# Expert rows of the list stages: second-table rows of a segment's last tile only, in a one-layer streaming encoder

## The chip, the cores and the metric

One core of one Trainium2 chip runs the whole layer for a prompt of 1024 frames and a running stream of 64 frames. The metric is the device time of one launch in microseconds (us), less is better.

## What is computed

The parts of the reference that matter here are the expert lookup (PEER) of every token, and what stands ahead of it.

```python
h = _layer_norm(x, ...)                               # 1088 tokens of 1024 floats
m = concat(RWKV7_group(h @ w_in), DiffAttn_group(h @ w_in)) @ w_out
h = _layer_norm(ALPHA * h + m)
# _peer, in blocks of 128 tokens:
q = (xb @ wq).reshape(128, 8, 2, 128)
s1, i1 = top_k(q[:, :, 0] . subkeys[:, 0], 16); s2, i2 = top_k(q[:, :, 1] . subkeys[:, 1], 16)
top, sel = top_k(s1[:, None] + s2[None, :], 16)       # 16 of 256 pairs for each of 8 heads
idx = i1 * 128 + i2 at sel; gate = softmax(top)
u = u_tab[idx]                                        # 128 rows of 1024 floats for each token
act = gelu(u . x)
v = v_tab[idx]                                        # 128 rows of 1024 floats for each token
h = _layer_norm(ALPHA * h + sum(gate * act * v))
```

Both tables have 16,384 rows of 4 KB. Each token reads 128 rows of the first and 128 of the second.

## The kernel before, in words

The tokens are cut into five **segments**: four of 256 prompt tokens (0 to 3) and one of the 64 tokens of the stream (4). A segment has **tiles** of 128 tokens; the tiles are numbered through, 0 to 7 for the prompt and 8 for the stream. A segment goes through **stages** in this order (`main_steps`): embed, then for each of four pairs of heads (0 to 3) rwkv, levels and chunks, with the attention of a pair woven between their cuts (`merged`), then project, norm, query, and one **list stage** (`topk`) for each tile. The query stage finds the 16 best keys of each head on VectorE (`best`), the list stage turns them into the list of 128 row numbers of each token (`idx`) and its gates. Segment 0 alone does project to topk tile by tile.

Beside these stages the rows of the tables are fetched and used. GpSimd issues every fetch as an indirect DMA (L757, 128 rows of 4 KB, one for each partition). Four of them are a **piece**.

- A **u piece** (`u_piece`, u_part) brings first-table rows of four of the 128 slots of all tokens of a tile. VectorE takes the dot product of each row with the token (L1461). A piece has two steps of two dot products each. Its ring, `ring_u`, has 8 rows, room for two pieces: GpSimd waits for `u_used` before it reuses a half.
- A **v piece** (`v_piece`, v_part) brings the 128 second-table rows of four tokens. TensorE multiplies them by the weights of these tokens (L1114, the weights lie on a diagonal of `spread_w`) and sums into `pacc`. A piece has two steps, one for each half of the 1024 columns. `ring_v` has room for two pieces too: GpSimd waits for `v_summed`.

So a tile of 128 tokens has 64 u steps and 64 v steps, and the tile of the stream 32 and 32. A **round** g holds the u steps of tile g and the v steps of tile g-1. It begins with `open` and ends with `close`. At `close` VectorE waits for all v steps of the round, adds `pacc` to the token (L1479), ScalarE applies gelu to the dots (L848), VectorE multiplies by the gates (L1486), and then normalizes the finished tile (L1426 to L1434). At `open` TensorE transposes the weights (L1126), ScalarE copies them and spreads the first two blocks (L823, L825), and only then may v steps of tile g-1 run. At `open` GpSimd also waits for the list of tile g (`idx_ready`). In the last rounds `ring_u` serves v pieces as well.

One list, made by `plan()` ahead of the launch, sets the order of all of this, and TensorE, VectorE, ScalarE and GpSimd each go through it in that order: a cut of a stage (`mix`), a u step, a v step, `open`, `close`. `spread` deals the u and v steps of a round over the cuts, in proportion to the shares in `BUDGET`, first number for u and second for v. The two rounds of a segment's tiles run beside the rest of that segment and the following one: round 2s beside the first half of segment s+1 and round 2s+1 beside the second half, up to and with its list stages, since the list of tile 2s+2 has to be there before round 2s+2 opens. Rounds 8 and 9 have no stage beside them (`alternate`).

The source passages that this rests on:

```python
BUDGET = {"embed": (0.065, 0.09), "pair": (0.67 / NJ, 0.54 / NJ), "project": (0.135, 0.055), "query": (0.085, 0.13), "topk": (0.045, 0.185)}
due_u = bool(left_u) and n_u - len(left_u) < round(sum_u * n_u)
due_v = bool(left_v) and n_v - len(left_v) < round(sum_v * n_v)
if before is not None:
    pool.wait_ge(S["v_summed"], before + 1)
```

The weights of the stages (sets of 1 to 1.5 MB), the input frames and the caches come over the queue of SyncE. It loads two sets ahead; at `keys_found`, when VectorE has the last key of a segment, it fetches a set, the input frames and the gain and bias of the next segment.

## Time and profile before

| | |
|---|---|
| median of 3 runs | 4333.65 us (4324.25 to 4346.85) |
| the profiled execution | 4320.37 us, span 4318.2 us |
| PE, DVE, POOL, ACT busy | 68%, 58%, 54%, 15% of the span |
| moved | 1330.61 MB, 308 GB/s over the span |
| of it by GpSimd's queue | 1145.45 MB |
| granted TensorE clock, mean | 0.807 |

PE is TensorE's matmul, DVE VectorE, ACT ScalarE and POOL GpSimd. The launch begins with segment 0, which has no rows to fetch until 402 us. After that, fetches run to the end. Busy shares are means over stages with different limits, so the stages have to be read one by one. The time of a stage can be read from where its first instruction stands on VectorE: L1669 begins a list stage, the first L1461 behind L1434 follows a segment's first embed tile.

### The profile page before, as it was taken

Reading aid. Unit: us, or ns where it says so; the run is one execution under the profiler, and the core shown is the slowest. Engines: PE = TensorE matmul, PEld = TensorE weight load, DVE = VectorE, ACT = ScalarE, POOL = GpSimd, SP = SyncE. Lnnn points to the kernel's source line nnn. Section 1 sums busy time; section 2 is a strip of 40 time slices with the busy share of each in tenths; the row PEclk is TensorE's granted clock in tenths of the full one; section 3 lists DMA queues with packets and bytes.
Section 4 is the critical chain, followed back from the end, with each engine's and each line's share of the span. In section 5 each row is a group of like instructions: output and inputs, shape, how many; then the busy total and the mean of one; then the engine's idle time right before and its main releaser. Section 6 shows DMA issues by size and latency. Waiting matters only on the chain.

```text
span 4318.2 us, 49152 instructions
## 1 busy us (share of the span) xinstructions
PE 2927.1 (68%) x18591; PEld 1589.8 (37%) x18591; DVE 2500.4 (58%) x5849; ACT 662.7 (15%) x1879; POOL 2313.6 (54%) x2194
## 2 busy tenths in 40 slices
PE   7886376777757777668568776777555555486676
PEld 5666354445414444345024333453112221231011
DVE  3438877665965555658756556569545455583311
ACT  3331122220002222101012112100011111000000
POOL 0001255555466655674656565564566566667665
PEclk9988667887879887779878887788777676778798
DMA  3125588789789987898888887898899889999997
GB/s 117 67 80 218 208 295 291 289 306 362 297 344 346 347 321 262 329 380 314 338 327 329 326 317 285 305 392 295 321 378 367 326 338 368 368 362 372 366 370 299
DMA packets 372965, 1330.61 MB, mean 308 GB/s; under 512 B 40348, under 2 KB 75576, under 8 KB 361592
## 3 DMA queue, kind: packets, MB, share of 16 engines
q0 software_dynamic: 314576, 1145.45, 70.4%
q1 hardware_dynamic: 58152, 182.02, 11.3%
q8 instruction: 147, 2.41, 0.2%
q14 instruction: 90, 0.74, 0.0%
HBM read 1315.76 MB, written 11.29 MB: 307 GB/s over the span
## 4 chain that ended last, share of the span: by engine, by line
PE 26%; DVE 20%; POOL 16%; issue 15%; DMA 10%; another core or an unknown queue 9%; ACT 3%; ACTq 0%; SPq 0%; DVEq 0%; POOLq 0%; PEldq 0%
POOL ring_u L757 8%; POOL ring_v L757 8%; PE pm L1075 6%; PE pacc L1114 6%; PE pm L1089 6%; DMA ring_u<-in_peer_u,idx 5%; DVE ring_u L1461 5%; DMA ring_v<-in_peer_v,idx_t 4%; PE pm L1094 2%; DVE arena L1719 1%; DVE arena L1720 1%; DVE arena L1722 1%; PE pm L1320 1%; DVE arena L1721 1%
## 5 line engine op out<-in xcount | busy, mean ns | idle before, releaser
L757 POOL DMA_INDIRECT ring_u<-in_peer_u,idx x1088 | 1169.4, 1075 | 1285.1 <-DVE dots L1461 579.8
L1461 DVE CUSTOM_DVE_ANT_0 ring_u<-ring_u,h 128x1024 f32<-128x1024 f32 x1088 | 1295.8, 1224 | 605.2 <-DMA ring_u<-in_peer_u,idx 506.9
L757 POOL DMA_INDIRECT ring_v<-in_peer_v,idx_t x1032 | 1083.7, 1050 | 669.5 <-PE pacc L1114 324.8
L1114 PE MATMUL pacc<-ring_v,spread_w 128*32 128x512 f32 x4128 | 1077.8, 744 | 513.7 <-DMA ring_v<-in_peer_v,idx_t 414.5
L1114 PEld LDWEIGHTS pacc<-ring_v,spread_w 128*32 128x32 f32 x4128 | 172.4, 121 | 1150.2 <-DMA ring_v<-in_peer_v,idx_t 804.1
L1075 PE MATMUL pm<-hT,wts 128*128 128x256 f32 (+2 forms) x2656 | 539.6, 362 | 14.7 <-DMA wts<-in_sets 5.4
L1089 PE MATMUL pm<-arena 64*64 64x64 f32 (+1 forms) x6256 | 362.0, 256 | 232.2 <-issue 107.4
L1075 PEld LDWEIGHTS pm<-hT,wts 128*128 128x128 f32 x2656 | 459.8, 207 | 133.1 <-issue 71.7
L1089 PEld LDWEIGHTS pm<-arena 64*64 64x64 f32 x6256 | 289.6, 157 | 387.2 <-issue 213.6
L1075 PE MATMUL pm<-wts,hT 128*128 128x384 f32 (+1 forms) x576 | 203.7, 509 | 4.9 <-DMA wts<-in_sets 4.9
L1075 PE MATMUL pm<-wts,mixT 128*128 128x128 f32 (+1 forms) x1152 | 161.7, 293 | 34.6 <-issue 25.1
L1075 PEld LDWEIGHTS pm<-wts,mixT 128*128 128x128 f32 (+1 forms) x1152 | 149.0, 201 | 57.2 <-issue 54.0
L1479 DVE SCALAR_TENSOR_TENSOR h<-h,pacc 128x1024 f32<-128x1024 f32 (+1 forms) x9 | 11.0, 1221 | 246.2 <-remote 135.3
L1075 PEld LDWEIGHTS pm<-wts,hT 128*128 128x128 f32 (+1 forms) x576 | 109.6, 193 | 96.0 <-issue 38.5
L1094 PE MATMUL pm<-arena,block_in 128*128 128x256 f32 (+1 forms) x360 | 119.4, 453 | 36.3 <-issue 20.4
L1617 DVE MEMSET pm<- 64x64 f32 (+1 forms) x48 | 6.2, 130 | 214.1 <-PE pm L1306 145.9
L1718 DVE MAX8 arena<-arena 128x8 f32<-128x128 f32 (+3 forms) x216 | 62.2, 288 | 76.1 <-ACT arena L1039 63.8
L1083 PE MATMUL pm<-block_in,arena 128*128 128x128 f32 (+1 forms) x72 | 15.0, 381 | 119.8 <-DVE arena L1434 119.8
L1320 PE MATMUL pm<-arena 128*128 128x128 f32 (+2 forms) x328 | 71.1, 388 | 29.1 <-ACT arena L996 21.8
L1461 DVE DVE_READ_ACCUMULATOR2_ANT dots<- 128x1 f32 x1088 | 89.1, 82 | 0.0
L1094 PEld LDWEIGHTS pm<-arena,block_in 128*128 128x128 f32 x360 | 68.6, 226 | 53.9 <-issue 23.2
L1306 PE MATMUL pm<-arena 64*128 64x512 f32 (+4 forms) x224 | 82.7, 548 | 0.0
(233 smaller groups left out, 2773.2 us busy)
## 6 DMA issues: line engine op xcount, KB each, us to landing
wts<-in_sets SPq DMA_DIRECT2D x82, 1536.0 KB
ring_u<-in_peer_u,idx POOLq DMA_INDIRECT x1088
ring_v<-in_peer_v,idx_t POOLq DMA_INDIRECT x1032
wts<-in_sets SPq DMA_DIRECT2D x11, 1024.0 KB
arena<-in_subkeys SPq DMA_DIRECT2D x5, 1024.0 KB
arena<-in_x_prompt SPq DMA_DIRECT2D x8, 512.0 KB
out<-arena SPq DMA_DIRECT2D x64, 64.0 KB
out<-h POOLq DMA_DIRECT2D x8, 512.0 KB
```

Of the source, the lines that this page charges most:

```text
L757: pool.indirect_dma_start(out=out, out_offset=None, in_=table, in_offset=bass.IndirectOffsetOnAxis(ap=index.bitcast(U32), axis=0)).then_in ...
L1075: x = pe.matmul(out, lhs(k), rhs(k), start=(k == 0), stop=(k == KT - 1 and not more))
L1089: x = pe.matmul(pm[h, bank, col:col + width], lhs[h], rhs[h], start=start, stop=stop, skip_group_check=True)
L1094: pe.matmul(pm[:, bank, 0:w], ident[:, :], old.rearrange("p c n -> p (c n)")[:, 0:w], start=True, stop=False, skip_group_check=True)
L1114: x = pe.matmul(pacc[out, c, :], spread_w[:, blocks % 2, quad, place % EIGHTH, :], row[:, c * 512:(c + 1) * 512], start=(place == 0), stop ...
L1306: x = pe.matmul(pm[0:r, bank, 0:m], qT[hc, sl(s, t)], keysT[hc, n:n + m], start=True, stop=True)
L1320: x = pe.matmul(pm[0:r, 4, 0:P], attT[0:m, b, 0:r], vals[0:m, b, :], start=(b == 0), stop=(b == nb - 1))
L1461: x = v.tensor_tensor_reduce(ring_u[:, row, :], ring_u[:, row, :], h1[:, g % 4, :], 1.0, 0.0, ALU.mult, ALU.add, dots[:, slot:slot + 1])
L1718: tl.link(v.max(values[:, 0:8], x))
L1719: tl.link(v.max_index(places[:, 0:8], values[:, 0:8], x))
L1720: tl.link(v.match_replace(work, values[:, 0:8], x, LOW))
L1721: tl.link(v.max(values[:, 8:16], work))
```

## The change

1. The list stages of segments 1, 2 and 3 (their last six cuts each, `lists`) are taken out of the cuts over which the two rounds of the segment before are dealt. The two rounds spread all their u and v steps over what is left, so the second of them closes behind the query stage.
2. Beside the list stages stand v steps of the round that follows: behind `open` of it, half (`AHEAD`) of the v steps of the last tile whose dot products have just ended, 32 of 64, and no u step.
3. The wait for the list of a tile moves from `open` to a new mark, `list`, which stands behind the list stages. That round then deals its 64 u steps and the other 32 v steps over the rest.

The list stages of segment 0 and of segment 4 stay as they were, and rounds 7 to 9 too. Nothing is added or removed on any engine: the same steps stand in another order.

```diff
+AHEAD = 0.5
...
-def spread(g, mixes):
-
-    left_u = [(q, part) for q in range(u_pieces(g)) for part in range(2)] if g < len(TILES) else []
-    left_v = [(q, c) for q in range(v_pieces(g - 1)) for c in range(2)] if g > 0 else []
+def u_steps(g):
+    return [(q, part) for q in range(u_pieces(g)) for part in range(2)]
+
+
+def v_steps(g):
+    return [(q, c) for q in range(v_pieces(g)) for c in range(2)] if g >= 0 else []
+
+
+def spread(g, left_u, left_v, mixes):
+
+    left_u, left_v = list(left_u), list(left_v)
     n_u, n_v = len(left_u), len(left_v)
-    order = [("open", g, None)]
+    order = []
...
     order = [("mix", None, x[0]) for x in merged(SEGMENTS[0])]
+    begun = 0
     for s in SEGMENTS[:-1]:
-        mixes = closed(s, 1) + merged(SEGMENTS[s.n + 1])
-        rounds = range(s.first_tile, s.first_tile + s.tiles)
+        after, behind = SEGMENTS[s.n + 1], s.first_tile + s.tiles
+        mixes = closed(s, 1) + merged(after)
+        lists = mixes[len(mixes) - sum(len(cuts("topk", after, t)) for t in range(after.tiles)):] if not after.sample else []
+        mixes = mixes[:len(mixes) - len(lists)]
+        rounds = range(s.first_tile, behind)
...
-            order += spread(g, mixes[at:end])
-            at = end
+            order += ([] if begun else [("open", g, None)]) + [("list", g, None)]
+            order += spread(g, u_steps(g), v_steps(g - 1)[begun:], mixes[at:end]) + [("close", g, None)]
+            at, begun = end, 0
+        if lists:
+            begun = 2 * int(AHEAD * v_pieces(behind - 1))
+            order += [("open", behind, None)] + spread(behind, [], v_steps(behind - 1)[:begun], lists)
...
             for kind, g, arg in order:
-                if kind == "open" and g < len(TILES):
+                if kind == "list":
                     seg, t = TILES[g]
                     pool.wait_ge(S["idx_ready"], g + 1)
```

Counted from `plan()`, the u and v steps that stand in each stretch (u + v = all):

| stretch | before | changed |
|---|---|---|
| segment 0 from its second norm, and segment 1 up to and with its query | 123 + 46 = 169 | 128 + 64 = 192 |
| lists of segment 1 | 5 + 18 = 23 | 0 + 32 = 32 |
| segment 2, and likewise 3: embed to rwkv of pair 2 | 54 + 56 = 110 | 62 + 31 = 93 |
| levels of pair 2 to norm | 56 + 34 = 90 | 55 + 44 = 99 |
| query | 12 + 16 = 28 | 11 + 21 = 32 |
| lists of segment 2, and likewise 3 | 6 + 22 = 28 | 0 + 32 = 32 |
| segment 4, round 6 | 64 + 64 = 128 | 64 + 32 = 96 |
| segment 4 from round 7, rounds 8 and 9 | 96 + 160 = 256 | as before |

On TensorE, at the end of the query stage of segment 2 and up to the first tile of embed of segment 3; L1370 are scores of the queries, L1126 (L1142 in the changed kernel) the transposed weights at `open`, L1083 (L1099) the transposes of an embed tile. Before:

```order
L1114 MATMUL pacc<-ring_v,spread_w 32x512 x4
L1370 MATMUL pm<-arena 128x128 x2
L1114 MATMUL pacc<-ring_v,spread_w 32x512 x96
L1126 MATMUL pacc<-block_in,wgt 128x128
L1083 MATMUL pm<-block_in,arena 128x128 x8
L1114 MATMUL pacc<-ring_v,spread_w 32x512 x16
```

Changed:

```order
L1130 MATMUL pacc<-ring_v,spread_w 32x512 x8
L1386 MATMUL pm<-arena 128x128 x2
L1130 MATMUL pacc<-ring_v,spread_w 32x512 x8
L1142 MATMUL pacc<-block_in,wgt 128x128
L1130 MATMUL pacc<-ring_v,spread_w 32x512 x128
L1099 MATMUL pm<-block_in,arena 128x128 x8
L1130 MATMUL pacc<-ring_v,spread_w 32x512 x8
```

The weights of the segment's last tile are now transposed ahead of the list stages, and 128 matmuls (32 steps) of that tile stand between them and the next segment's first transposes.

On GpSimd's queue, the same place: the u and v fetches up to the first u piece of the next round. Before (the last u piece and the v piece behind it already belong to round 4):

```order
L757 DMA ring_u<-in_peer_u,idx 128x1024 x4
L757 DMA ring_v<-in_peer_v,idx_t 128x1024 x12
L757 DMA ring_u<-in_peer_u,idx 128x1024 x4
L757 DMA ring_v<-in_peer_v,idx_t 128x1024 x16
L757 DMA ring_u<-in_peer_u,idx 128x1024 x4
L757 DMA ring_v<-in_peer_v,idx_t 128x1024 x16
L757 DMA ring_u<-in_peer_u,idx 128x1024 x4
```

Changed:

```order
L773 DMA ring_u<-in_peer_u,idx 128x1024 x4
L773 DMA ring_v<-in_peer_v,idx_t 128x1024 x28
L805 DMA out<-h 128x1024
L773 DMA ring_v<-in_peer_v,idx_t 128x1024 x44
L773 DMA ring_u<-in_peer_u,idx 128x1024 x4
L773 DMA ring_v<-in_peer_v,idx_t 128x1024 x8
```

Between the last u piece of tile 3 and the first of tile 4 there are now 72 v fetches in a row, 18 pieces: two of tile 2 and 16 of tile 3, with the store of a finished tile among them.

On VectorE, where round 3 closes. Before, behind the last instructions of the second list and the last dot products:

```order
L1708 TENSOR_TENSOR gates<-arena 128x8x16
L1461 ISA ring_u,dots<-ring_u,h 128x1024
L1461 ISA dots 128x1
L1461 ISA ring_u,dots<-ring_u,h 128x1024
L1461 ISA dots 128x1
L1479 SCALAR_TENSOR_TENSOR h<-h,pacc 128x1024
L1486 TENSOR_TENSOR wgt<-dots,gates 128x128
L1426 BN_STATS st<-h 128x6 x2
```

Changed, behind the last key of the query stage and ahead of the first list (L1685):

```order
L1738 MAX_INDEX arena<-arena 128x8
L1495 SCALAR_TENSOR_TENSOR h<-h,pacc 128x1024
L1502 TENSOR_TENSOR wgt<-dots,gates 128x128
L1442 BN_STATS st<-h 128x6 x2
L1443 BN_AGGR mv<-st 128x2
L1445 RECIPROCAL sd<-sd 128x1
L1446 TENSOR_SCALAR h<-h,mv,sd 128x1024
L1449 TENSOR_TENSOR h<-h,ln 128x1024
L1450 TENSOR_TENSOR h<-h,ln 128x1024
L1685 CAST arena<-arena 128x8x32
```

The close stands ahead of the lists, and VectorE has no dot product from there to embed.

## Rows read from the trace of the kernel before

**Rows 1.** The page: busy time of the engines, and GpSimd's queue.

```profile
PE 2927.1 (68%) x18591; PEld 1589.8 (37%) x18591; DVE 2500.4 (58%) x5849; ACT 662.7 (15%) x1879; POOL 2313.6 (54%) x2194
...
q0 software_dynamic: 314576, 1145.45, 70.4%
```

**Rows 2.** Windows by stage: from:to, us, then each engine's busy, PEclk, DMA share, GB/s.

```profile
500.00:737.00 237.00, 155.24 (x1208) 113.15 (x1208) 188.66 (x351) 60.73 (x165) 129.08 (x106) 0.72 0.75 269
737.00:1061.00 324.00, 236.30 (x1827) 150.15 (x1831) 192.51 (x356) 61.35 (x174) 189.72 (x174) 0.81 0.87 328
1061.00:1169.00 108.00, 87.74 (x443) 60.06 (x436) 87.85 (x369) 12.08 (x34) 45.41 (x47) 0.91 0.72 273
2080.00:2172.00 92.00, 46.52 (x146) 7.93 (x146) 62.62 (x137) 5.14 (x12) 53.36 (x53) 0.79 0.92 351
2172.00:2555.00 383.00, 288.21 (x1938) 152.06 (x1940) 214.74 (x405) 76.60 (x205) 232.32 (x221) 0.84 0.88 333
2555.00:2890.00 335.00, 231.13 (x1713) 144.00 (x1708) 200.38 (x350) 57.26 (x148) 194.19 (x180) 0.78 0.84 317
2890.00:3018.00 128.00, 99.23 (x473) 60.82 (x471) 107.92 (x443) 12.92 (x37) 61.56 (x64) 0.89 0.85 314
3109.00:3516.00 407.00, 241.28 (x1239) 97.79 (x1239) 194.73 (x405) 53.12 (x181) 260.38 (x250) 0.73 0.92 350
3941.00:4136.00 195.00, 115.91 (x309) 19.01 (x308) 80.69 (x130) 3.85 (x7) 136.99 (x138) 0.80 0.97 374
```

**Rows 3.** The page's costliest groups: the dot product, x count, busy, mean ns, idle before.

```profile
L1461 DVE CUSTOM_DVE_ANT_0 ring_u<-ring_u,h 128x1024 f32<-128x1024 f32 x1088 | 1295.8, 1224 | 605.2 <-DMA ring_u<-in_peer_u,idx 506.9
```

**Rows 4.** Timeline of DVE, lists to embed, segments 1, 2, 3: start, us, instruction, [idle before].

```profile
1181.06 0.73 DVE L1669 CAST arena<-arena 128x256 bf16<-128x256 uint32 x1
...
1245.86 1.23 DVE L1461 CUSTOM_DVE_ANT_0 ring_u<-ring_u,h 128x1024 f32<-128x1024 f32 x1
...
2080.05 0.73 DVE L1669 CAST arena<-arena 128x256 bf16<-128x256 uint32 x1
...
2131.17 0.39 DVE L1708 TENSOR_TENSOR gates<-arena 128x128 f32<-128x128 f32 x1
2131.74 1.23 DVE L1461 CUSTOM_DVE_ANT_0 ring_u<-ring_u,h 128x1024 f32<-128x1024 f32 x1 [0.18 <-DVE gates L1708]
...
2158.90 1.22 DVE L1479 SCALAR_TENSOR_TENSOR h<-h,pacc 128x1024 f32<-128x1024 f32 x1 [24.78 <-remote]
2160.16 0.29 DVE L1486 TENSOR_TENSOR wgt<-dots,gates 128x128 f32<-128x128 f32 x1
...
2171.89 1.22 DVE L1461 CUSTOM_DVE_ANT_0 ring_u<-ring_u,h 128x1024 f32<-128x1024 f32 x1
...
3015.57 0.73 DVE L1669 CAST arena<-arena 128x256 bf16<-128x256 uint32 x1
...
3109.37 1.22 DVE L1461 CUSTOM_DVE_ANT_0 ring_u<-ring_u,h 128x1024 f32<-128x1024 f32 x1
```

**Rows 5.** Timeline around that close: ScalarE's last spread, TensorE's next v steps.

```profile
2163.37 0.26 ACT L825 ACTIVATE spread_w<-wgt_t 128x32 f32<-128x32 f32 x1
...
2173.87 5.57 PE L1114 MATMUL pacc<-ring_v,spread_w 128*32 128x512 f32 x32
```

**Rows 6.** Timeline of POOL in these lists: first fetch of pieces 25 and 27, 28 and 30.

```profile
2091.41 0.93 POOL L757 DMA_INDIRECT ring_v<-in_peer_v,idx_t  x1 [0.30 <-issue]
...
2104.39 0.93 POOL L757 DMA_INDIRECT ring_v<-in_peer_v,idx_t  x1 [2.89 <-PE pacc L1114]
...
2114.33 0.94 POOL L757 DMA_INDIRECT ring_v<-in_peer_v,idx_t  x1 [0.30 <-issue]
...
2136.39 0.93 POOL L757 DMA_INDIRECT ring_v<-in_peer_v,idx_t  x1 [7.36 <-PE pacc L1114]
```

**Rows 7.** L757 alone, 2080 to 2134: ns min/median/max of a fetch's issue.

```profile
L757 POOL DMA_INDIRECT ring_v<-in_peer_v,idx_t x25: 932/938/1989, 2078.9 to 2128.1; - x25
L757 POOL DMA_INDIRECT ring_u<-in_peer_u,idx x8: 933/937/1132, 2086.3 to 2113.1; - x8
```

More of the change, by code:

```diff
@@ L244, in spread @@
     assert not left_u and not left_v
-    return order + [("close", g, None)]
+    return order
 def alternate(g):
-    us = [("u", g, (q, part)) for q in range(u_pieces(g)) for part in range(2)] if g < len(TILES) else []
-    vs = [("v", g - 1, (q, c)) for q in range(v_pieces(g - 1)) for c in range(2)]
+    us = [("u", g, x) for x in u_steps(g)] if g < len(TILES) else []
+    vs = [("v", g - 1, x) for x in v_steps(g - 1)]
     out, n = [], BESIDE if us else 0
@@ L254, in alternate @@
         out += us[i * len(us) // n:(i + 1) * len(us) // n] + vs[2 * i:2 * i + 2]
-    return [("open", g, None)] + out + vs[2 * n:] + [("close", g, None)]
+    return [("open", g, None)] + ([("list", g, None)] if us else []) + out + vs[2 * n:] + [("close", g, None)]
 def ring_homes():
@@ L1469, in extra @@
             def extra(kind, g):
-                if kind == "open" and g < len(TILES):
+                if kind == "list":
                     if folds(g) > 1:
```

## The prediction

> **What bounds the kernel now.** I read the page first, for the shares. No engine is full: PE 68%, DVE 58%, POOL 54% [rows 1]. So I cut the span into stages with the windows. There the DMA share stands out: 0.97 in round 8, where no stage runs beside the rows, and 374 GB/s; 0.92 in round 6 (3109 to 3516); 0.88 and 0.84 in the two halves of segment 3; but 0.75 in the part of segment 1 that has only u steps and 0.72 in its query stage [rows 2]. The fetches are what fills the time after 402 us, and a stage costs more than its bytes where VectorE is the slower one. The query stage is such a place: VectorE is busy 107.9 of 128.0 us [rows 2]. GpSimd's queue moved 1145.45 MB [rows 1] in 2176 fetches (272 pieces of each table, four fetches in each), 0.526 MB each; a step stands for two of them, 1.05 MB, and at 374 GB/s for **2.8 us** of DMA time. For VectorE a u step is two dot products of 1224 ns [rows 3], **2.4 us**.
>
> Then the timeline at the end of a segment. From the first instruction of the list stages to the first dot product of the next segment it is 92 us in segment 2, 94 in segment 3 and 65 in segment 1 [rows 4]. Within it VectorE has its lists until 2131.6, then two dot products, then it stands 24.8 us until the last v step is summed, and closes the round in 13 us more [rows 4]. So v steps end last there, and it is this wait that the change moves.
>
> **The sum, part by part.** The numbers of steps are those counted in the section on the change. The base is the profiled execution, 4320.4 us.
>
> *Segment 1 up to its query.* It takes 23 more steps. Five are u steps in a stretch where VectorE is 189 of 237 us busy [rows 2]: 5 x 2.4 = **+12 us**. Of the 18 v steps four fall into the query stage, where the DMA share is 0.72 and VectorE sets the pace: nothing, and 4 x 2.8 if that cover is gone. The other 14 fall where the share is 0.87 [rows 2]; a price between nothing (they fit into idle DMA time) and 2.8 us (DMA is the bound). I take half, 1.4: **+20 us**.
>
> *The list stages of segments 1, 2 and 3.* VectorE's work there is no longer the limit: 51.5 us from 2080.05 to the end of L1708, of which five u steps in it are 12, leaves 39. What ends the stage is TensorE's 32 v steps, 16 pieces through a ring of two. Nothing else is between them, and embed stands behind them on TensorE. The close costs TensorE little now: from L1479 to the last spread took 4.7 us [rows 4, 5]. The first two pieces are in the ring by then and took 5.6 us (32 records, four steps) [rows 5], and the first half is free after 3. The remaining 14 pieces are seven turns of the ring. A turn is the time from the first fetch of a piece to the first fetch of the next but one: 13.0 us between 2091.41 and 2104.39, where no u piece came between; but 22.1 us between 2114.33 and 2136.39 [rows 6], when SyncE loaded the next segment's weights and frames at `keys_found`. I take 13.0, and 8 us once for that load (9 us more on one half of the ring, less on the other). So 5 + 3 + 7 x 13.0 + 8 = **107 us**. Against 65, 92 and 94 that is +42, +15, +13: **+70 us**. For segments 2 and 3 a u step leaves the query stage ahead, 2 x 2.4: **-5 us**. Their query stages take five more v steps each, at nothing, since VectorE is busy 84% of it [rows 2].
>
> What is queued behind: VectorE's first dot products of embed wait for u rows that GpSimd issues only behind the 16 v pieces, so VectorE stands for some 107 - 39 - 13 = 55 us in each stage (13 for the close with its norm and embed's first norm, as between 2158.90 and 2171.89 [rows 4]), where it now stands for 24.8 us. GpSimd's wait for the list, now behind these v pieces, ends long before it is reached and costs nothing. The store of a finished tile moves to the fifth v piece of the list stage; its tile is normalized by then.
>
> *First halves of segments 2 and 3.* 17 steps fewer, 25 v steps less and 8 u steps more. The DMA share is 0.88 and VectorE is busy 215 of 383 us [rows 2], so DMA sets most of the pace, and the eight u steps fit (234 of some 340 us). The saving is between 1.4 us a step (the chain of a stage is as long as its rows) and 3.5 us (383 us / 110 steps). I take 2.5, near to 2.8 x 0.88: 2 x 17 x 2.5 = **-85 us**.
>
> *Second halves, without the query.* Nine steps more where the share is 0.84 [rows 2]: between 0 and 2.8, I take 2.0: 2 x 9 x 2.0 = **+36 us**.
>
> *Segment 4, round 6.* 32 v steps fewer, since their half of tile 5 has gone beside segment 3's lists. 407 us for 128 steps at a share of 0.92 [rows 2], 3.2 us a step and the fullest stage with mixing. Again 2.5, as VectorE's 64 u steps stay: **-80 us**, between -45 and -102.
>
> Sum: 12 + 20 + 70 - 5 - 85 + 36 - 80 = **-32 us**, which gives 4288 for the profiled execution. The median of the runs stands 13.3 us above that execution, so I forecast **4302 us**. In short: bytes are moved out of the crowded segment 4 and into segment 1, which has idle DMA, and the price is three list stages that are slower.
>
> **The rule that speaks against it.** Fetches issued while VectorE works on lists take longer at times: of 33 in 2080 to 2134 the median is 0.94 us, the longest 1.99 [rows 7]. The Trainium skill, page "SBUF — State Buffer", section "Who interferes with whom", says that a VectorE operation in a two-port mode (copy, cast, tensor_scalar) shuts GpSimd out of the port with which it writes descriptors, for the whole instruction. By that, more fetches beside the lists would mean more such delays; with the median where it is, the trace shows it for single fetches alone.
>
> **Rivals.**
>
> 1. *The ring paces the list stage slower than 13 us a turn.* The place is GpSimd's wait for `v_summed` in the 16 pieces; nobody else has a fetch in flight, so each half waits for its rows, its eight matmul groups and the next issue in series. Against it: 13.0 us seen at the same place; for it: 22.1 us seen two pieces later [rows 6]. There are 7 x 3 = 21 turns. The gain is gone from 1.5 us more a turn, and it is slower by over 0.5% from 2.5 us more. At 17 us: +84, a result of 4386. Chance 0.13.
> 2. *The freed stages don't shrink.* Rwkv, levels and chunks are chains over TensorE, ScalarE and VectorE. If these are nearly as long as the rows beside them, a step taken out gives 1.4 us: -48 and -45 in place of -85 and -80, the sum +40, a result of 4374. For it: DMA shares below 0.9; against it: 0.92 in round 6. Chance 0.12.
> 3. *Moved steps cost the same where they go as where they leave.* At 2.3 us for each v step in or out: 12 + 32 + 70 - 5 - 78 + 41 - 74 = -2, a result of 4332. Chance 0.25.
> 4. *Lists delay fetches.* If each fetch beside VectorE's 39 us of lists took the longest 1.99 us and 0.30 between, the eight of a turn take 18.3 us, 5.3 more in two turns of each stage: +32, a result of 4334. This is what the rule named above would make. The median in rows 7 speaks against it. Chance 0.05.
>
> That the steps don't move as said is excluded by the order of the instructions.
>
> **Chances and range.** About 0.5% (22 us) is what a measurement of this kernel can tell from no change. Faster by more than that is my forecast, together with the case that round 6 and the first halves give back 3.2 us a step (4256): 0.45. Within it: rivals 3 and 4, 0.30. Slower: rivals 1 and 2, 0.25. The likeliest case alone spans 4256 to 4312. For 8 in 10 the range goes from 4245 (that best case, and the 14 v steps of segment 1 nearly free) to 4378, past rival 2 and short of rival 1 at 17 us.
>
> **What would show it.** Right: from L1685, the first list instruction, to the first dot product of the next segment about 107 us in all three places; turns of 13 us there; DVE idle some 55 us ahead of that dot product; L1495 without a long wait; round 6 some 80 us shorter; query stages as long as before; DMA share below 0.8 nowhere but in segment 1. Wrong: turns of 15 us or more, a first half of segment 3 over 360 us, round 6 over 360 us, or a query stage that is longer than 135 us.

## The result: half a per cent slower

The changed kernel takes 4337.02 us (median of 42 runs, 4305.73 to 4368.59) where the kernel before took 4319.90 beside it (42 runs): a ratio of **1.0048, 95% interval 1.0030 to 1.0065**. (Here and below the ratio is the estimate that belongs to the interval; the quotient of the two medians can differ from it, here 1.0040.) The forecast was 4302 us, faster. The measured time lies inside the range, but on the other side of no change. The profiled executions differ by 27.0 us in span (4345.2 against 4318.2), at a granted clock of 0.805 against 0.807, so the clock explains little of it.

The page of the changed kernel first: busy times, GpSimd's queue, and the group of the v fetches, whose last column is the idle time of GpSimd ahead of them and what ended most of it.

```profile
PE 2967.3 (68%) x18591; PEld 1615.4 (37%) x18591; DVE 2501.5 (58%) x5849; ACT 667.6 (15%) x1884; POOL 2318.4 (53%) x2194
...
q0 software_dynamic: 314576, 1145.45, 70.5%
...
L773 POOL DMA_INDIRECT ring_v<-in_peer_v,idx_t x1032 | 1087.5, 1054 | 829.5 <-PE pacc L1130 503.4
```

The work is the same [rows 1], to the byte. What grew is how long GpSimd stands ahead of a v fetch: 829.5 us, of which 503.4 for TensorE to free a half of `ring_v`; before, the same group had 669.5 and 324.8. Ahead of a u fetch it stands less: 1148.5 us against 1285.1, so ahead of both kinds together 1978 against 1955 us. The 23 us more are about what the kernel lost.

The windows by stage (from:to, us, each engine's busy time with its count, PEclk, DMA share, GB/s), to be laid beside [rows 2]:

```profile
500.00:735.00 235.00, 129.38 (x1004) 95.58 (x1004) 190.37 (x351) 51.61 (x138) 122.84 (x108) 0.73 0.76 274
...
735.00:1119.00 384.00, 279.42 (x2168) 164.55 (x2168) 208.53 (x384) 71.43 (x201) 229.79 (x210) 0.83 0.86 323
1119.00:1234.00 115.00, 79.04 (x430) 56.08 (x428) 99.03 (x423) 13.04 (x34) 45.31 (x47) 0.87 0.75 283
1234.00:1350.00 116.00, 74.99 (x258) 13.11 (x259) 47.79 (x111) 5.35 (x13) 66.48 (x70) 0.90 0.89 331
...
2179.00:2294.00 115.00, 74.53 (x257) 13.07 (x257) 47.23 (x110) 5.34 (x13) 64.92 (x68) 0.90 0.88 329
2294.00:2650.00 356.00, 257.09 (x1766) 147.22 (x1766) 234.79 (x439) 76.11 (x203) 211.32 (x187) 0.81 0.85 313
...
2985.00:3118.00 133.00, 104.15 (x504) 64.76 (x500) 105.68 (x434) 14.08 (x36) 66.89 (x68) 0.90 0.86 321
3118.00:3239.00 121.00, 75.10 (x258) 13.18 (x259) 47.94 (x114) 5.47 (x14) 67.76 (x71) 0.87 0.88 320
3239.00:3549.00 310.00, 198.58 (x991) 103.15 (x993) 193.74 (x405) 52.48 (x182) 204.70 (x182) 0.65 0.92 350
```

The list stage of segment 2 ran at 351 GB/s before [rows 2]; with 16 v pieces and no u piece it runs at 329 (what part of this is the ring is looked at below). Round 6 (the last line) has the same 350 GB/s as before and is shorter by what was taken out of it. The part of segment 1 that had idle DMA (500 to 735) moves 274 GB/s where it moved 269.

From such marks on VectorE's timeline (first instruction of the lists or, in the changed order, the close ahead of them; first dot product of the next segment; and so on) the account of the whole change is:

| stretch | before | changed | difference | forecast |
|---|---|---|---|---|
| start to the lists of segment 1 | 1181.1 | 1233.7 | +52.6 | +32 |
| three list stages | 64.8, 91.8, 93.8 | 116.2, 115.4, 120.4 | +101.6 | +70 |
| first halves, segments 2 and 3 | 378.9, 383.9 | 358.9, 355.9 | -48.0 | -85 |
| second halves | 324.7, 331.9 | 339.9, 335.0 | +18.3 | +36 |
| queries | 130.6, 127.9 | 130.3, 133.3 | +5.1 | -5 |
| segment 4, round 6 | 406.9 | 309.9 | -97.0 | -80 |
| the rest | 801.8 | 796.4 | -5.4 | 0 |
| sum | | | +27 | -32 |

Executions of the same order differ in such stretches by more than one would like. Nine of the kernels here, the changed one among them, have the changed order and two halves for u pieces up to the first close ahead of lists, and it stands at 1230.6 to 1258.1 us in them (mean 1242); the order of before was profiled three times up to there (before, e4, e12) and gave 1181.1 to 1191.1 (mean 1187). So the first line is sound (+54 between the means), terms of 5 us say nothing, and a difference of 20 us between two single traces doesn't either.

**One list stage up close.** VectorE in segment 2, from the close to the first dot product of segment 3 (start, us, instruction, idle before in brackets); it answers to [rows 4].

```profile
2178.87 1.22 DVE L1495 SCALAR_TENSOR_TENSOR h<-h,pacc 128x1024 f32<-128x1024 f32 x1
...
2224.73 0.39 DVE L1724 TENSOR_TENSOR gates<-arena 128x128 f32<-128x128 f32 x1
...
2287.23 1.42 DVE L1442 BATCH_NORM_STATS2 arena<-arena 128x6 f32<-128x512 f32 x2 [62.11 <-PEq L559]
...
2294.26 1.23 DVE L1477 CUSTOM_DVE_ANT_0 ring_u<-ring_u,h 128x1024 f32<-128x1024 f32 x1
```

L1495 has no wait, as foretold: the 24.8 us of [rows 4] are gone. Behind the lists VectorE now stands **62.1 us**, from the end of the second list to the first norm of embed; `PEq L559` is the barrier at a segment's end (`leave`), which TensorE signals behind its last v step. On TensorE (the last v steps of the round that closes, the transposed weights at `open`, the first four v steps of the next, the last, the first transposes of embed):

```profile
2154.20 1.90 PE L1130 MATMUL pacc<-ring_v,spread_w 128*32 128x512 f32 x10 [0.23 <-DMA ring_v<-in_peer_v,idx_t]
2180.57 0.45 PE L1142 MATMUL pacc<-block_in,wgt 128*128 128x128 f32 x1 [24.46 <-DVE wgt L1502]
2183.29 5.37 PE L1130 MATMUL pacc<-ring_v,spread_w 128*32 128x512 f32 x32 [2.28 <-ACT spread_w L841]
...
2284.86 1.91 PE L1130 MATMUL pacc<-ring_v,spread_w 128*32 128x512 f32 x10 [0.24 <-DMA ring_v<-in_peer_v,idx_t]
...
2294.37 1.94 PE L1099 MATMUL pm<-block_in,arena 128*128 128x128 f32 x8 [7.60 <-issue]
```

The wait has changed sides. Before, VectorE stood 24.8 us at the close for TensorE's last v step, and TensorE then only 6.8 us for the new weights. Now TensorE has ended the round's v steps at 2156.1, while VectorE is still busy with the keys of the query stage, and stands **24.5 us** until the close gives it weights. Over the whole kernel TensorE's waits for these weights (`wgt`) grew from 24.8 to 108.6 us. The forecast had no such wait.

From 2178.87 to the end of the last v step it is 107.9 us, against the 107 of the forecast. Then come 7.5 us that it left out: the first norm of embed now begins behind the v steps. On GpSimd (first fetches of list pieces 2, 9, 10 and 11, ahead of them the last fetch of piece 1):

```profile
2160.11 0.93 POOL L773 DMA_INDIRECT ring_v<-in_peer_v,idx_t  x1 [0.30 <-issue]
2187.22 0.94 POOL L773 DMA_INDIRECT ring_v<-in_peer_v,idx_t  x1 [26.19 <-PE pacc L1130]
...
2237.22 0.94 POOL L773 DMA_INDIRECT ring_v<-in_peer_v,idx_t  x1 [0.41 <-PE pacc L1130]
...
2244.29 0.94 POOL L773 DMA_INDIRECT ring_v<-in_peer_v,idx_t  x1 [2.41 <-PE pacc L1130]
...
2250.32 0.93 POOL L773 DMA_INDIRECT ring_v<-in_peer_v,idx_t  x1 [1.36 <-PE pacc L1130]
```

The turn of the ring shown is 13.1 us (2237.22 to 2250.32), the longest of the ordinary ones, which took 11.9 to 13.1; the two turns beside the loads at `keys_found` are longer, 20.5 and 20.3. What the forecast did not speak of stands between the first two lines: both halves are full at 2161, TensorE can free none before the close, no u piece is allowed to follow, and GpSimd issues nothing for **26.2 us**. At the other two places it is 35.4 us (segment 1) and 24.1 (segment 3). The windows of the standstill and of the turns behind it:

```profile
2161.00:2187.00 26.00, 4.16 (x21) 1.32 (x25) 23.95 (x78) 4.23 (x9) 0.04 (x1) 0.50 0.14 51
2187.00:2275.00 88.00, 61.33 (x209) 10.30 (x202) 35.16 (x93) 1.13 (x4) 50.41 (x54) 0.94 0.94 346
```

The queues move 51 GB/s in the first and 346 in the second, and VectorE is busy 24 of the 26 us. The waits of the list stage (engine, what waits, for what: us in total, times, longest):

```profile
PEld pacc L1130 <- DMA ring_v<-in_peer_v,idx_t: 74.3, 54, 3.7
...
DVE arena L1442 <- PEq L559: 62.1, 1, 62.1
...
POOL ring_v L773 <- PE pacc L1130: 51.0, 12, 26.2
```

TensorE waits for rows all the time and GpSimd for halves, and VectorE has nothing to do behind its lists. With the DMA share at 0.94 while the ring turns, the rows in flight can be only part of the bound; how large a part is what e1 and e11 try.

### The profile page after: what moved, and what is told of

The parts are those of the page before. It is cut to its first block, busy times and chain, and to the rows that moved or that the text cites. A ratio compares the mean times of both kernels' runs of the same rounds, so it can differ in the third digit from the quotient of the medians.

```text
span 4345.2 us, 49139 instructions
## 1 busy us (share of the span) xinstructions
PE 2967.3 (68%) x18591; PEld 1615.4 (37%) x18591; DVE 2501.5 (58%) x5849; ACT 667.6 (15%) x1884; POOL 2318.4 (53%) x2194
## 4 chain that ended last, share of the span: by engine, by line
PE 25%; DVE 21%; POOL 19%; DMA 13%; issue 12%; another core or an unknown queue 6%; ACT 3%; PEldq 0%; ACTq 0%; DVEq 0%; SPq 0%; PEld 0%; POOLq 0%
POOL ring_u L773 10%; POOL ring_v L773 9%; DMA ring_v<-in_peer_v,idx_t 8%; PE pm L1091 7%; PE pacc L1130 6%; DVE ring_u L1477 6%; PE pm L1105 5%; DMA ring_u<-in_peer_u,idx 5%; PE pm L1110 2%; DVE arena L1735 2%; DVE arena L1738 2%; DVE arena L1736 1%; DVE arena L1737 1%; PE pm L1336 1%
## 5 line engine op out<-in xcount | busy, mean ns | idle before, releaser
L773 POOL DMA_INDIRECT ring_u<-in_peer_u,idx x1088 | 1170.5, 1076 | 1148.5 <-DVE dots L1477 429.4
L773 POOL DMA_INDIRECT ring_v<-in_peer_v,idx_t x1032 | 1087.5, 1054 | 829.5 <-PE pacc L1130 503.4
L1130 PE MATMUL pacc<-ring_v,spread_w 128*32 128x512 f32 x4128 | 1092.0, 736 | 445.9 <-DMA ring_v<-in_peer_v,idx_t 368.6
L1091 PE MATMUL pm<-hT,wts 128*128 128x256 f32 (+2 forms) x2656 | 559.7, 373 | 18.3 <-issue 9.0
L1091 PEld LDWEIGHTS pm<-hT,wts 128*128 128x128 f32 x2656 | 479.6, 217 | 144.1 <-issue 87.1
L1442 DVE BATCH_NORM_STATS2 arena<-arena 128x6 f32<-128x512 f32 (+1 forms) x18 | 12.5, 692 | 199.1 <-PEq L559 191.9
L1495 DVE SCALAR_TENSOR_TENSOR h<-h,pacc 128x1024 f32<-128x1024 f32 (+1 forms) x9 | 11.0, 1220 | 190.9 <-PE pacc L1130 164.1
L1734 DVE MAX8 arena<-arena 128x8 f32<-128x128 f32 (+3 forms) x216 | 62.1, 288 | 78.8 <-ACT arena L1055 71.1
L1099 PE MATMUL pm<-block_in,arena 128*128 128x128 f32 (+1 forms) x72 | 16.7, 413 | 130.2 <-DVE arena L1450 113.9
```

What stands on the lines that cost most here:

```text
L773: pool.indirect_dma_start(out=out, out_offset=None, in_=table, in_offset=bass.IndirectOffsetOnAxis(ap=index.bitcast(U32), axis=0)).then_in ...
L1091: x = pe.matmul(out, lhs(k), rhs(k), start=(k == 0), stop=(k == KT - 1 and not more))
L1130: x = pe.matmul(pacc[out, c, :], spread_w[:, blocks % 2, quad, place % EIGHTH, :], row[:, c * 512:(c + 1) * 512], start=(place == 0), stop ...
L1734: tl.link(v.max(values[:, 0:8], x))
```

## Experiments

In short, what is tried is whether the ring of two is what makes the list stages dear (called theory R below); beside it stand the u steps that were moved ahead, the place of the barrier, and that a v step costs about the same wherever it stands. Ratios are to the kernel before on the same chip, with the 95% interval; e1 to e4, e5 to e8 and e9 to e12 ran together. Stage times are those of one profiled execution each, with the spread given above.

### e1: the 16 pieces beside the lists walk over four halves

`ring_u` is empty there. The table of homes is now made by walking `plan()`, so that each piece, u or v, waits for the last occupant of its own half. This table serves the later experiments too.

```diff
+LIST_HALVES = [0, 1, 2, 3] * 3 + [0, 1, 0, 1]
...
+    for kind, g, arg in plan():
+        if kind not in ("u", "v") or arg[1] != 0:
+            continue
+        if kind == "u":
+            n = u_before(g) + arg[0]
+            half = HALVES + n % 2
+        else:
+            n = pieces_before(g) + arg[0]
+            half = in_lists.get(n, n % 2 if n < wide_from else (n - wide_from) % 4)
         times[half] += 1
-        homes.append((half, times[half], last[half]))
-        last[half] = n
+        homes[kind, n] = (half, times[half], last[half])
+        last[half] = (kind, n)
```

> The changed kernel, with one thing altered: the 16 v pieces of each list stage go through four halves (ring_v and ring_u, which has no u piece there), not two. Theory R (the ring of two sets the list stage: each half waits for its rows, its matmuls and the next issue in series, and GpSimd stands 26 us ahead of the close because both halves are full): four pieces are fetched ahead of the close, turns shrink towards 2.8 us of DMA time a step, and each list stage takes 95 to 100 us from the close to the next segment's first dot product, not 115 to 120. Three times 16 to 20 us: 50 to 60 us faster than the change, 4270 to 4285, about 1% faster than before. Theory S (the list stages are as long as their bytes, and the loss is that the other stages don't give back what is taken out of them): the list stages stay over 110 us, and the whole stays within 15 us of the change, 4325 to 4340.

Measured: 4271.92 us, **0.9899 (0.9867 to 0.9931)**; against the changed kernel's 1.0048 that is 1.5% less, for one table of buffers. The list stages take 102.8, 103.4 and 101.6 us, and the windows of segment 2's lists, of the part of them in which the pieces turn, and of its query stage read:

```profile
2136.00:2239.00 103.00, 66.72 (x257) 12.68 (x257) 47.69 (x110) 5.34 (x13) 60.91 (x63) 0.86 0.91 351
...
2144.00:2227.00 83.00, 62.44 (x240) 11.37 (x232) 35.55 (x92) 1.13 (x4) 53.68 (x56) 0.94 0.96 371
...
2005.00:2136.00 131.00, 103.15 (x504) 63.27 (x496) 105.97 (x435) 13.75 (x36) 76.64 (x76) 0.90 0.94 350
```

329 GB/s has become 351 beside the lists, and 346 has become 371 where the pieces turn. GpSimd shows the other part: it fetches pieces 2 and 3 into `ring_u` ahead of the close, and stands 9.3 us where it stood 26.2.

```profile
2119.47 1.84 POOL L787 DMA_INDIRECT ring_u<-in_peer_v,idx_t  x1 [0.30 <-issue]
...
2130.16 0.95 POOL L787 DMA_INDIRECT ring_u<-in_peer_v,idx_t  x1 [5.12 <-DVE dots L1487]
...
2144.11 0.94 POOL L787 DMA_INDIRECT ring_v<-in_peer_v,idx_t  x1 [9.27 <-PE pacc L1140]
```

R holds in the time of the whole; the list stages are a little longer than the 95 to 100 us that it gave them. Of the other stretches, segment 2's first half is shorter as well (334.5 us against 358.9), which no part of R named. It is not to be put down to the edit: e6 and e11, with the same steps there, took 363.8 and 352.9.

### e2: 11 pieces ahead in place of 16, ring of two

```diff
-AHEAD = 0.5
+AHEAD = 0.34375
```

> The changed kernel with AHEAD = 11/32, so that 22 v steps stand in each list stage (as many as before the change) and 42 in the round behind. Each list stage loses five pieces at 6.35 us, 32 us, 95 us in all. Theory R (v steps in a list stage cost 3.2 us each, and less elsewhere where VectorE or a chain covers them): the ten steps cost 1.5 to 2 us each in the first halves of segments 2 and 3 and 3 us in round 6, 60 to 70 us in all: 25 to 35 us faster than the change, 4302 to 4312. Theory S (a moved step costs the same wherever it stands, as bytes): no difference to the change beyond 10 us, 4327 to 4347.

Measured: 4308.42 us, 0.9981 (0.9951 to 1.0011). The list stages take 85.2, 85.2 and 84.4 us: 31, 30 and 36 us less for ten steps, over 3 us a step. The first halves grow by 22 and 17, round 6 by 43. The intervals of this run and of the change don't overlap: fewer steps beside the lists is better with a ring of two, as R expects.

### e3: the kernel before, only without u steps beside the lists

```diff
-            order += spread(g, mixes[at:end])
+            dealt = list(mixes[at:end])
+            if g == rounds[-1] and not SEGMENTS[s.n + 1].sample:
+                n = sum(len(cuts("topk", SEGMENTS[s.n + 1], t)) for t in range(SEGMENTS[s.n + 1].tiles))
+                dealt[-n:] = [(x[0], 0.0, x[2]) for x in dealt[-n:]]
+            order += spread(g, dealt)
```

> The kernel before with one part of the change alone: the u steps of the list stages of segments 1, 2 and 3 (5, 6, 6) stand ahead of the lists; the v steps of the older tile stay in them and the round closes behind them, as before. VectorE's list work is 39 us instead of 51, but the last v step still ends the round. Theory R: the list stage ends with v steps through the ring of two, 22 steps at 3.2 us and the close of 13 us at its end: 85 us, some 7 us less each, and the u steps ahead of it cost 2.4 us each where VectorE is busy: +12 to +14 each. Sum 0 to +25 us against before. If it is over 10 us faster, the early end of the dot products is itself worth something, and the loss of the change lies in the v steps alone.

Measured: 4310.87 us, 0.9978 (0.9940 to 1.0016): not to be told from the kernel before. But the trace gives the price of a moved u step. Ahead of segment 1's lists it costs +31.5 us for five (1212.6 against 1181.1), and in segments 2 and 3, whose first and second halves and queries grow by 35.6 and 21.6 us for six each, 5.9 and 3.6 us a step. (e4 has the order of before in segment 2 and took 11 us more for that stretch, so the 5.9 may be 4.1.) The list stages give back 11.8, 30.6 and 32.6. The forecast had 2.4 us for such a step, VectorE's own time.

The list stages are where the expectation missed: they take 53.0, 61.2 and 61.2 us, not 85, though 22 v steps stand in the last two and the ring has two halves. In segment 2 TensorE had 109 records of them left (8 a step, so 14 of 22) when VectorE began its lists: with the close behind the lists it had run ahead while VectorE searched keys. A close ahead of the lists does not allow that, and so the 24.5 us and 26.2 us of the changed kernel belong to the place of the close as much as to the ring. No run takes the two apart.

### e4: the change at one of its three places, the lists of segment 3

```diff
-... if not after.sample else []
+... if after.n == 3 else []
```

> The change at the last of its three places alone (the list stages of segment 3, and rounds 4 to 6 around them); segments 1 and 2 as before, but for the u steps of segment 3's rounds. Round 6 has 32 v steps fewer: -97 us as in the trace of the change. Segment 3 takes up these 32: 28 in its stages ahead of the lists (embed to norm +24, query +4) and 4 in its lists. Theory S (a step costs the same everywhere): 24 x 2.8 = +67, lists +27: 0 +- 15 us against before. Theory R (the stages of segment 3 are DMA-bound at 0.84 to 0.88 and have room): 24 x 1.8 = +43, lists +27: 25 us faster than before, 4295.

Measured: 4305.43 us, 0.9976 (0.9941 to 1.0011); 15 us below the kernel before by the medians, between what R and theory S foretold, and not to be told from either. Ahead of segment 3's lists the first half takes 423.8 us (383.9 before), the lists 115.0, round 6 takes 311.1. Segment 1 has exactly the order of the kernel before and took 1190.0 us up to its lists against 1181.1; by these 9 us, e3's 31 may be 23, and by the 27 us over which the changed order spreads there, less again.

### e5 and e6: the barrier's signal ahead of the last v steps, ring of two and of four

VectorE's 62 us end at TensorE's and ScalarE's `leave`, which stand behind the yield at which the v steps of the last cut are run. They go ahead of it:

```diff
-                        yield "second"
                         if j == s.tiles - 1:
                             leave(pe, "pe")
+                        yield "second"
```

> The changed kernel with one edit: TensorE and ScalarE signal that they are through with a segment's stages ahead of the last cut of its last list stage, not behind it. In the trace of the change VectorE stood 62.1 us ahead of the first norm of the next embed and was let go by TensorE's signal, which comes only behind all 32 v steps; then 7 us of norm ran with TensorE idle. Theory B (this barrier is on the path): that norm moves beside the last v pieces, and the way from the close to the first dot product falls from 115 to 120 to 107 to 112 us in each of the three places: 21 to 25 us faster than the change, 4315. Theory N (embed waits for the u rows anyway, which GpSimd issues behind the last v piece): within 6 us of the change, 4337.

> Four halves for the v pieces of the list stages, and the early signal of TensorE and ScalarE. With four halves the v steps ended at 2226.7 and the norm began at 2232.1, the first dot product at 2239.2. Theory B: 12 us less in each place: 36 us faster than with four halves alone, 4236. Theory N: no gain, 4272.

Measured: e5, the changed kernel with it, 4361.41 us, 1.0027 (0.9994 to 1.0060); e6, e1 with it, 4314.59 us, 0.9916 (0.9881 to 0.9951). Both include the value without the edit (1.0048; 0.9899). The first dot product does come 7 to 13 us sooner (list stages of 108.2, 108.4, 108.7 and of 90.2, 90.3, 89.8), and segments 2 and 3 in e5 as a whole (first half to lists) take 948 and 941 us where the changed kernel took 944.4 and 944.6. The rows say why, VectorE in e6 behind the lists of segment 2:

```profile
2262.02 0.69 DVE L1452 BATCH_NORM_STATS2 arena<-arena 128x6 f32<-128x512 f32 x1
...
2278.37 1.23 DVE L1487 CUSTOM_DVE_ANT_0 ring_u<-ring_u,h 128x1024 f32<-128x1024 f32 x1 [10.09 <-DMA ring_u<-in_peer_u,idx]
...
2295.08 0.16 DVE L1455 RECIPROCAL arena<-arena 128x1 f32<-128x1 f32 x1 [12.72 <-issue]
...
2298.64 1.23 DVE L1487 CUSTOM_DVE_ANT_0 ring_u<-ring_u,h 128x1024 f32<-128x1024 f32 x1
```

The norm is done early, and then VectorE waits 10.1 us for u rows, which are fetched behind the v rows. The barrier had been the last releaser of a wait that the rows end anyway. The intervals don't exclude a gain of up to 0.5%; that there is none is what the rows show.

### e7, e8 and e9: how many pieces, with four halves

e7 is e6 with 11 pieces, e8 with 24 (`AHEAD` 0.75), e9 is e1 with 11 pieces (without the early signal).

```diff
-AHEAD = 0.5
-LIST_PIECES = 16
+AHEAD = 0.34375
+LIST_PIECES = 11
-LIST_HALVES = [0, 1, 2, 3] * 3 + [0, 1, 0, 1]
+LIST_HALVES = [0, 1, 2, 3] * 2 + [0, 1, 0]
```

> As the run before, with 11 v pieces in each list stage and not 16. With two halves this cut the list stages by 30 to 36 us each and gave 29 us in all. With four halves the list stage runs at its DMA rate (2.8 us a step), so moving ten steps of each out of it should give less: 0 to 15 us either way around the run before. Theory S (bytes cost the same everywhere) says exactly none.

> The other way: 24 v pieces in each list stage. 16 more steps there at 2.8 us, 45 us each, 134 in all; taken out of the first halves (segments 2 and 3) and round 6, which VectorE then bounds: its u steps and norms keep it busy 232 of 340 us, and round 6 194 of 310. Theory R: the first halves give back 25 us each and round 6 35 us, and 16 steps more fit nowhere else: 30 to 50 us slower than with 16 pieces. Theory S: no difference.

> Four halves for the v pieces of the list stages and 11 pieces in each, not 16, without the early signal. With the early signal this was 0.9866 of before, and 16 pieces 0.9916. If the early signal is worth nothing (four halves with 16 pieces: 0.9899 without it, 0.9916 with it), this gives 0.985 to 0.988. If it is worth its 7 us in each place, 0.991.

Measured: e7 4283.82 us, 0.9866 (0.9812 to 0.9921); e8 4334.96 us, 0.9970 (0.9936 to 1.0003); e9 4301.18 us, 0.9868 (0.9816 to 0.9919). e7 and e9 are equal within 0.5% on each side, the third comparison in which the early signal shows no gain. e7 against e8 prices a v step with 26 moved at each place (25 in the first halves): the list stages go from 62.1, 65.4, 64.0 to 135.0, 134.6, 130.1, **2.7 us a step**; the first halves of segments 2 and 3 give back 50.6 and 48.3, **1.9 a step**; round 6 gives back 77.8, **3.0 a step**. (By the medians e7 is 31 us faster than e6, more than the 15 foretold, though their intervals overlap, and e8 20 us slower, less than the 30 to 50.) So by the traces steps that go past the lists of segments 1 and 2 lose, and those that leave segment 4 win a little.

### e10: e9, and the u pieces of round 0 over four halves as well

In round 0 there is no v piece, so `ring_v` is empty.

```diff
-            half = HALVES + n % 2
+            half = HALVES + n % 2 if g else (n + 2) % 4
...
```

> The run before and the 32 u pieces of round 0 over four halves too: ring_v lies idle until round 1. It tests why segment 1 up to its close grew by 53 us in the change and by 31 us where its u steps alone were moved ahead, when I had put 2.4 us to a u step. Theory Q (the u ring of two couples GpSimd to VectorE: it stood 138 us for dot products in 415 to 735, and then VectorE waits for rows that were issued late): 15 to 30 us faster than the run before. Theory D (VectorE and the chain of the stages are the whole price, rows are in time: VectorE waited for rows only 24 us there): within 8 us.

Measured: **4281.41 us, 0.9807 (0.9756 to 0.9858)**, the fastest of all; e9 beside it had 4301.18, and the intervals overlap, so the step from e9 is not shown. The lists of segment 1 begin at 1230.5 us in place of 1256.1, but that is no measure of it: e1 began them at 1230.6 with the u pieces in two halves. What the trace does show lies in the stretch itself: from 500 to 735 the queues move 299 GB/s where the nine other kernels of this order move 269 to 279, and VectorE is busy 206 us where it is 184 to 194 in those. The waits from 410 to 740 of e9, then from 410 to 730 of e10:

```profile
POOL ring_u L787 <- DVE dots L1487: 129.3, 20, 17.8
```

```profile
POOL ring_v L787 <- DVE dots L1487: 53.8, 5, 15.4
POOL ring_u L787 <- DVE dots L1487: 49.1, 5, 17.8
```

GpSimd's wait for dot products fell from 129 to 103 us (129 to 143 in the nine). So a part of the "idle DMA" in segment 1 was GpSimd without a free half; whether its end shortens the whole is open.

### e11: e1 with four halves for the first four pieces only

```diff
-LIST_HALVES = [0, 1, 2, 3] * 3 + [0, 1, 0, 1]
+LIST_HALVES = [0, 1, 2, 3] + [0, 1] * 6
```

> The changed kernel with 16 v pieces in each list stage, of which only the first four use four halves; the other twelve turn in two. It splits the 65 us that four halves gave: two more pieces fetched ahead of the close (GpSimd stood 26 us there with both halves full), or the turns in series. Two pieces more ahead: 11 us each, 34 us in all, if that is all of the gain beside the turns; 8 turns fewer in series by 1.5 us each give 9 us a place. Expected 30 to 40 us faster than the change: 0.996 to 0.998 of before. If only the depth during the lists counts: 1.003.

Measured: 4348.69 us, 0.9968 (0.9934 to 1.0003), between the changed kernel's 1.0048 and e1's 0.9899. Fetching pieces 2 and 3 ahead of the close brings about half of the gain of four halves, the faster turns the other half; the intervals allow a quarter to four fifths.

### e12: e9 with segment 1 left as before

```diff
-... if not after.sample else []
+... if after.n in (2, 3) else []
```

> As the first run of this set, but with segment 1 and its lists as before the change, so in two of the three places. Segment 4 gives up 22 v steps at 3.0 us (66 us), and segment 2, not segment 1, has to take them. If segment 1 with its idle DMA is the better place for them (share 0.75 to 0.87 against 0.88): 10 to 20 us slower than with three places, 0.990. If its u steps, moved ahead of the lists, cost what they did in the run with the dot products alone (31 us for five, less 12 in the lists), segment 1 is no bargain: equal or up to 10 us faster, 0.984 to 0.987.

Measured: 4292.58 us, 0.9862 (0.9806 to 0.9917), equal to e9. Segment 1 up to its lists takes 1191.1 us and its lists 64.1, but segment 2's first half 436.8 (380.4 in e9). No gain is to be seen from the 22 v steps beside segment 1's lists.

## Why the prediction was wrong

**The step that failed is the price of the moved steps.** The forecast took 2.5 us a step back from where they left, and charged nothing to 1.4 us for each of the 18 v steps that went into segment 1, as into idle DMA time, and 2.4 for its five u steps. Up to the first dot product of segment 2 the changed kernel has 32 v steps more (its u steps are only moved), and takes 104 us longer: 3.25 us a step (2.95 to 3.4 when e5 and e4, which have the same two orders up to there, stand in). Round 6 has 32 v steps fewer and is 97 us shorter: 3.0 a step. What left the crowded segment was paid in full where it went. That is rival 3, and it had a chance of 0.25; its 4332 us is 5 us from the result, but by luck: its price of 2.3 a step is too low at both ends, and it kept the list stages at +70. A second term was missing altogether: with the close ahead of the lists TensorE waits 24.5 us for VectorE, and GpSimd 26.2 us for TensorE.

None of the four signs of being wrong came (turns 11.9 to 13.1, segment 3's first half 355.9 us, round 6 309.9, query stages 130.3 and 133.3), and yet the sign was wrong: they watched single stages, and not segment 1 up to its lists nor the list stages as a whole. Point by point:

- *Segment 1 ahead of its lists*, +52.6 for +32. The u term was mis-sized: 2.4 us a step forecast, 4.5 to 6.3 by e3 (23 to 31 us for five), one trace in a stretch that spreads over 27 us elsewhere. e3 and the changed kernel differ in the 18 v steps alone there: 1233.7 - 1212.6 = 21 us, and 20 was foreseen (with the same spread). A likely reason is the ring and not VectorE's time: from 409 to 736 GpSimd waited 140.3 us for a half of `ring_u` before (137.9 in the changed kernel), and two more halves (e10) brought 299 GB/s there. The DMA share of 0.75 meant at least in part "no buffer", not "room".
- *The list stages*, +101.6 for +70. The 107 us were right to the end of the last v step (107.9), and so were the 8 us of load; that the number fits to 1 us is in part luck, since six turns took 4 us less than foreseen (81.9 with the load, not 86) and the last one 5 more (17.7, not 13). Missing were the 7 us of embed's norm behind it, and all that stands ahead of the close. Four halves are worth 1.5% of the kernel (e1), and about half of that is what is fetched ahead of the close (e11). Of the norm's 7 us e5, e6 and e7 with e9 show no gain when it is done earlier.
- *First halves*, -48 for -85. Here 25 v steps left and eight u steps came. The -48 is rival 2's number for them, 1.4 us a step, but its reason (chains nearly as long as the rows) need not be the right one. At the 1.9 us a v step of e7 and e8, the 25 are worth 48 in each half, 96 in both; what came back was 48, so the eight u steps cost some 24 us a half, 3 us each. e4 points the same way: in its segment 3 eight u steps and six v steps more cost 40 us, which leaves 3.6 for a u step. "The eight u steps fit" is thus the part that was wrong. In the changed kernel's first half of segment 3 GpSimd waits 76.2 us for dot products to free a half of `ring_u` (38.0 before) and 12.6 for v steps (54.8 before). That split is worked out from two pairs of traces and not from a run of its own.
- *Second halves*, +18 for +36, and *round 6*, -97 for -80: mis-sized in the kernel's favour, the latter near the "best case" of 3.2 a step (3.0). *Query stages*: as forecast, within the spread.
- *Rival 1* (turns above 13) did not come, but e1 shows that its place was the right one to look at: the same turns with four halves are faster. *Rival 2* did not come in round 6, which gave 3.0 a step; for the first halves see above.
- *Rival 4*: of the 20 v fetches issued while VectorE worked on these lists (2186 to 2225) the median issue was 0.940 us and the longest 1.382; all that is over 0.94 adds up to 1 us. Delays of single fetches, as in [rows 7], and no longer turns from them: the rule of the Trainium skill ("SBUF — State Buffer", "Who interferes with whom") was at work in single fetches at most, and this trace shows no cost above that 1 us.

What ties this together is argued and not shown for each stretch: three terms that the forecast held apart, u steps by VectorE's time, v steps by DMA share, turns of the ring, hang on one thing, when a half comes free. Runs show it for the list stages (e1, e11) and, in rate only, for segment 1 (e10).

**What stays open.** The prices of u and v steps in the first halves are not separated by a run of their own. No run keeps the close behind the lists and puts the next tile's v steps elsewhere, so the cost of the close's new place is known from waits alone. Why one order takes 1230.6 to 1258.1 us up to its first lists is not explained. And whether e10 beats e9 by the 0.5% of its medians needs more runs.

## To carry to other kernels

An idle DMA share is no spare room until the trace says why the queue was idle: if the issuing engine was waiting for a buffer, moved transfers can cost the full price there, and the buffer is the first thing to try. Before transfers of one kind are put by themselves beside other work, look at which buffers that phase leaves empty: lending `ring_u` to the v rows turned +0.5% into -1.0% (with fewer pieces and round 0 widened too -1.9%, of which the last steps are within the noise). When a wait is removed by moving a barrier, look at who waits on its other side: VectorE's 24.8 us at the close became TensorE's 24.5. And of a wait, ask what would end it if its releaser came earlier: the barrier ended VectorE's 62 us, and moving it showed no gain.

## What was not expected of the hardware

- Pieces of 2.1 MB (four fetches) that turned through two halves moved, together with SyncE's 3.5 MB, 346 GB/s (2187 to 2275 in the changed kernel), and through four halves 371 (2144 to 2227 in e1). The 329 and 351 of the whole list stages hold the standstill at the close too.
- A turn of the two halves that ran beside SyncE's loads at `keys_found` (1.5 MB of weights, two frames and the gain and bias of 0.5 MB each) took 20.5 and 20.3 us against 11.9 to 13.1 for the others: 8 us for 3.5 MB, once on each half. By that the loads took their time from the rows, though all queues together moved 390 GB/s from 2205 to 2235.
- Between nine executions of one order (each of another kernel, all the same up to there) a stretch of 1231 us took up to 27 us longer, and whole runs of the kernel before ranged over 61 us (4286.02 to 4347.38).
